# Weights cast inside the first tile: fp32 into SBUF, cast on VectorE and ScalarE, stored back as bf16

**Profile.** One profiled execution on the slowest core, in us unless ns is written; L12 is line 12 of the kernel. 1 busy time (PEld: TensorE's weight loads), 2 busy tenths in 40 slices (PEclk: granted clock), 3 DMA queues, 4 the chain that ended last, 5 costly groups with the idle time before them and its releaser, 6 DMA issues.

```text
span 1827.1 us, 29799 instructions; the slowest of 8 cores (1809.3 to 1827.1 us)
## 1 busy us (share of the span) xinstructions
PE 1499.3 (82%) x9440; PEld 715.6 (39%) x9440; DVE 646.6 (35%) x1032; ACT 662.9 (36%) x1160; POOL 393.0 (22%) x613
## 2 busy tenths in 40 slices
PE   0434003998999989998999899989999899989996
PEld 0111001453445434543454344544454345434442
DVE  1201000543434344434353334434343434342533
ACT  1201001543255334533454335432553245333531
POOL 0201000322132223222132203221322232220412
PEclk9867556999999999999999999999999999989998
DMA  6989999564965578565956396548655775549451
GB/s 112 149 150 146 123 110 179 191 219 122 220 206 186 162 202 237 168 190 159 263 156 202 114 237 215 204 138 232 191 190 157 209 230 173 184 149 269 128 179 52
DMA packets 172550, 324.57 MB, mean 178 GB/s; under 512 B 19568, under 2 KB 60656, under 8 KB 171632
## 3 DMA queue, kind: packets, MB, share of 16 engines
q1 hardware_dynamic: 171072, 297.37, 55.5%
q0 software_dynamic: 1328, 25.30, 12.1%
HBM read 322.20 MB, written 50.86 MB: 204 GB/s over the span
## 4 chain that ended last, share of the span: by engine, by line
PE 65%; issue 6%; SPq 6%; DVE 6%; DMA 6%; another core or an unknown queue 4%; POOL 4%; ACT 3%; DVEq 0%; POOLq 0%; ACTq 0%
PE ps_pb L212 33%; PE ps_pb L263 11%; PE ps_pb L360 6%; PE ps_pb L283 6%; PE ps_pb L379 4%; SPq L990 3%; DMA sb_wn<-w_b 2%; SPq L1014 2%; DMA sb_xa<-x 2%; DVE sb_big L764 2%; ACT sb_HP L502 2%; SPq L1006 1%; PE ps_pb L297 1%; POOL sb_sso L900 1%
## 5 line engine op out<-in xcount | busy, mean ns | idle before, releaser
L212 PE MATMUL ps_pb<-sb_hT,sb_wn 128*128 128x512 bf16 x3072 | 706.2, 386 | 85.4 <-DMA sb_wn<-w_b 46.0
L212 PEld LDWEIGHTS ps_pb<-sb_hT,sb_wn 128*128 128x128 bf16 x3072 | 301.3, 99 | 453.7 <-issue 120.2
L283 PE MATMUL ps_pb<-sb_big,sb_wn 128*32 128x512 bf16 x2048 | 128.9, 394 | 132.9 <-DMA sb_wn<-w_b 122.0
L263 PE MATMUL ps_pb<-sb_wn,sb_hT 128*128 128x512 bf16 x1024 | 227.5, 383 | 9.0 <-DVE sb_u L670 8.1
L263 PEld LDWEIGHTS ps_pb<-sb_wn,sb_hT 128*128 128x128 bf16 x1024 | 100.9, 99 | 133.0 <-issue 14.5
L283 PEld LDWEIGHTS ps_pb<-sb_big,sb_wn 128*32 128x32 bf16 x2048 | 61.5, 99 | 193.2 <-issue 150.9
L955 POOL TENSOR_TENSOR sb_U<-sb_U,sb_FP 128x512 f32<-128x512 f32 x32 | 42.6, 1361 | 386.1 <-DVE sb_FP L720 386.1
L906 POOL TENSOR_TENSOR sb_yb<-sb_FP 128x512 bf16<-128x512 f32 x64 | 81.0, 1266 | 207.6 <-DVE sb_FP L784 207.6
L360 PE MATMUL ps_pb<-sb_big,sb_wn 128*128 128x512 bf16 x512 | 121.1, 379 | 5.5 <-DVE sb_big L764 5.5
L716 DVE CAST sb_HP<-sb_U 128x512 bf16<-128x512 f32 x64 | 27.4, 428 | 269.0 <-ACT sb_U L557 269.0
L212 PE MATMUL ps_pb<-sb_big,sb_wn 128*128 128x512 bf16 x512 | 119.6, 379 | 0.0
(11 more groups left out here) (94 smaller groups left out, 1614.0 us busy)
## 6 DMA issues: line engine op xcount, KB each, us to landing
sb_wn<-w_b SPq DMA_DIRECT2D x768, 256.0 KB, 4.3
sb_big<-usc SPq DMA_DIRECT2D x256, 135.0 KB, 5.2
w_b<-w POOLq DMA_DIRECT2D x22, 1024.0 KB, 48.9
sb_xa<-x SPq DMA_DIRECT2D x32, 512.0 KB, 4.7
sb_U<-x SPq DMA_DIRECT2D x32, 512.0 KB, 5.6
out<-sb_U SPq DMA_DIRECT2D x32, 512.0 KB, 6.8
usc<-sb_u SPq DMA_DIRECT2D x64, 136.0 KB, 6.8
w_b<-w POOLq DMA_DIRECT2D x4, 512.0 KB, 19.6
```

Of the source, the lines that this page charges most:

```text
L212: i = e.matmul(pb[b][:], lhsT=wap[:, kc * 128:(kc + 1) * 128], rhs=src[:, kc, :], start=(kc == 0), stop=(kc == 7))
L263: i = e.matmul(pb[b][:], lhsT=hT[:, t % 2, kc, s * 128:(s + 1) * 128], rhs=wap[:, (kc % 2) * 512:(kc % 2) * 512 + 512], start=(kc == 0), s ...
L283: i = e.matmul(pb[b][32 * g:32 * g + 32, :], lhsT=wap[:, g * 256 + j * 32:g * 256 + j * 32 + 32], rhs=u4[:, c, g, 4 * j:4 * j + 512], star ...
```

**Old kernel.**

- time, median of 3 runs: 1827.37 us (1824.19 to 1829.91)
- the profiled execution: time / span of its slowest core: 1828.7 / 1827.1 us
- spans of the 8 cores: 1809.3 to 1827.1 us
- mean granted TensorE clock of a core: 0.934 to 0.941
- busy, share of the span: PE / DVE / ACT / POOL: 82% / 35% / 36% / 22%
- HBM read / written: 322.20 / 50.86 MB

**Task.**

```python
h = rms_norm(x, norm_g)                              # (B, S, 1024)
c_val, c_gate, c_z, q, k, v, g_lr, g_r, m_conv, m_gla = split(h @ w_in)
# branch A: GLU, causal depthwise convolution (31 taps), layer norm, silu, gate, projection
u = conv31(c_val * sigmoid(c_gate), conv_w) + conv_b
y_conv = (silu(layer_norm(u)) * silu(c_z)) @ w_conv_out
# branch B: gated linear attention in chunks, 4 heads, key width 128, value width 256
log_a = log_sigmoid(g_lr @ gate_w2 + gate_b) / 16
o = rms_norm(gla_chunked(q, k, v, log_a))
y_gla = (o * silu(g_r)) @ w_gla_out
# merge, output projection, residual, final norm
y = sigmoid(m_conv) * y_conv + sigmoid(m_gla) * y_gla
out = rms_norm(x + y @ w_out, final_g)
```

**Modification.** Tile 0 loads the 88 units other than the convolution's as fp32 into five staging buffers (`wf`). VectorE casts two of three and ScalarE one of three into `wn`; the program places each cast six units ahead of its use. All 96 units are stored from `wn` to `w_b` within tile 0. The convolution's 8 blocks are built on VectorE from a table of taps and a 32 x 32 identity. `wn` shrinks from 18 to 11 buffers; from tile 3 on the memory of `wf` serves as 10 more. Constants, casts of small weights, and the order of the first loads move too: x comes first, and all four row blocks of x have their own buffers in tile 0; the decay gate of tile 0 is computed behind the second GLU channel block.

```diff
-NR = 18
+NB = 11
+NS = 5
+LEAD = 6
+TE = 3
+EARLY = TE * N_U
+RING = [NB + i for i in range(2 * NS)] + [(EARLY + i) % NB for i in range(NB)]
...
+def stored_in(u):
+
+    return 0
...
+        self.fresh = [g < EARLY and not is_conv(g % N_U) and stored_in(g % N_U) >= g // N_U for g in range(n)]
+        self.built = [g < N_U and is_conv(g) for g in range(n)]
+        self.slot = [g % NB if g < EARLY else RING[(g - EARLY) % len(RING)] for g in range(n)]
+        self.keep = [g < EARLY and stored_in(g % N_U) == g // N_U for g in range(n)]
...
+                self.stage[g], self.stage_use[g] = k % NS, k // NS + 1
+                self.engine[g] = "A" if k % 3 == 2 else "D"
...
-        wn = sb("wn", [128, NR, 1024], BF16)
+        wn = sb("wn", [128, NB, 1024], BF16)
+        wf = sb("wf", [128, NS, 1024], F32)
+        wfb = wf[:].rearrange("p s t -> p (s t)").bitcast(BF16).rearrange("p (s t) -> p s t", s=2 * NS)
...
             for t in range(n_tiles):
                 more = t + 1 < n_tiles
                 banks([0, 1, 2, 3, 4, 5, 7])
                 for c in range(8):
                     glu(t, c)
+                    if t == 0 and c == 1:
+                        gate_in(0)
+                        gate_z(0)
...
+            def casts(t, uid):
+
+                while turn_cast["next"] < len(W.staged) and W.staged[turn_cast["next"]] <= t * N_U + uid + LEAD:
+                    g = W.staged[turn_cast["next"]]
+                    turn_cast["next"] += 1
+                    if W.engine[g] != "D":
+                        continue
+                    if W.prev[g] is not None:
+                        q.wait_ge(*unit_done(W.prev[g] // N_U, W.prev[g] % N_U))
+                    if W.stores_before[g]:
+                        q.wait_ge(s_ws[W.slot[g]], 16 * W.stores_before[g])
+                    q.wait_ge(s_wf[W.stage[g]], 16 * W.stage_use[g])
+                    e.tensor_copy(out=slot(g), in_=wf[:, W.stage[g], :]).then_inc(d_wc, 1)
+
+            def conv_weights(c):
+                q.wait_ge(c_cst, 16)
+                g = U_CONV(c)
...
+                e.tensor_tensor(out=slot(g).rearrange("p (k m) -> p k m", k=32),
+                                in0=taps[:, c, :].unsqueeze(2).to_broadcast([128, 32, 32]),
+                                in1=delta.unsqueeze(1).to_broadcast([128, 32, 32]), op=ALU.mult).then_inc(d_bc, 1)
...
-            e.dma_start(out=gw2[:], in_=gw2_d).then_inc(c_gw, 16)
-            casts(8)
+            constants()
             for s in range(4):
                 rsqrt_x(0, s)
-            casts(NR + 4)
+            small_weights()
...
+                at = t * N_U + uid
+                while loaded[0] < W.n and loaded[0] < at + (NB if loaded[0] < EARLY else len(RING)):
                     g = loaded[0]
...
                     loaded[0] += 1
+                    store_weights(at)
+                    if W.built[g]:
+                        continue
+                    if W.fresh[g]:
+                        k = W.staged.index(g)
+                        if k >= NS:
+                            q.wait_ge(*cast_done(W.staged[k - NS]))
+                        e.dma_start(out=wf[:, W.stage[g], :], in_=w_f[g % N_U]).then_inc(s_wf[W.stage[g]], 16)
+                        continue
...
+            def store_weights(at):
+                while stored[0] < min(at + 2, EARLY):
+                    g = stored[0]
+                    stored[0] += 1
+                    if W.keep[g]:
+                        if W.built[g]:
+                            q.wait_ge(d_bc, g - U_CONV(0) + 1)
+                        else:
+                            q.wait_ge(*cast_done(g))
+                        e.dma_start(out=w_b[g % N_U], in_=slot(g)).then_inc(s_ws[W.slot[g]], 16)
...
+            load_x(0, 0)
+            e.dma_start(out=FP[:, 8, 0:128], in_=cst_d[:, 0:128]).then_inc(c_id, 16)
             e.dma_start(out=pp[:], in_=pp_d).then_inc(c_pp, 16)
             e.dma_start(out=Gn[:], in_=ng_d.partition_broadcast(128)).then_inc(c_gn, 16)
+            load_x(0, 1)
+            load_weights(0, 2 - NB)
...
             for t in range(n_tiles):
                 more = t + 1 < n_tiles
                 for c in range(8):
-                    load_weights(t, U_CV(c))
+                    load_weights(t, U_CG(c))
                     store_u(t, c)
```

More of the change, by code:

```diff
@@ L36, with is_conv, __init__ @@
 N_U = 96
-CASTS = [(a, 2) for a in range(0, 8, 2)] + [(a, 4) for a in range(8, N_U, 4)]
+NB = 11
[4 more added lines that the diff above has]
+RING = [NB + i for i in range(2 * NS)] + [(EARLY + i) % NB for i in range(NB)]
+def is_conv(u):
+    return 24 <= u < 32
+def stored_in(u):
+    return 0
+class Weights:
+    def __init__(self, n_tiles):
+        n = n_tiles * N_U
+        self.n = n
+        self.fresh = [g < EARLY and not is_conv(g % N_U) and stored_in(g % N_U) >= g // N_U for g in range(n)]
+        self.built = [g < N_U and is_conv(g) for g in range(n)]
+        self.slot = [g % NB if g < EARLY else RING[(g - EARLY) % len(RING)] for g in range(n)]
+        self.keep = [g < EARLY and stored_in(g % N_U) == g // N_U for g in range(n)]
+        self.stage, self.stage_use, self.engine, self.cast = {}, {}, {}, {}
+        self.land, self.store_no, self.stores_before, self.prev = {}, {}, {}, {}
+        casts = {"D": 0, "A": 0}
+        landed, stored, last = {}, {}, {}
+        staged = []
+        for g in range(n):
+            sl = self.slot[g]
+            self.prev[g] = last.get(sl)
+            self.stores_before[g] = stored.get(sl, 0)
+            last[sl] = g
+            if self.fresh[g]:
+                k = len(staged)
+                self.stage[g], self.stage_use[g] = k % NS, k // NS + 1
+                self.engine[g] = "A" if k % 3 == 2 else "D"
+                casts[self.engine[g]] += 1
+                self.cast[g] = casts[self.engine[g]]
+                staged.append(g)
+            elif not self.built[g]:
+                landed[sl] = landed.get(sl, 0) + 1
+                self.land[g] = landed[sl]
+            if self.keep[g]:
+                stored[sl] = stored.get(sl, 0) + 1
+                self.store_no[g] = stored[sl]
+        self.staged = staged
+        self.stored_at = {g % N_U: g for g in range(n) if self.keep[g]}
 class Queue:
@@ L124, in build_nc, with slot @@
         pb = pb + [pb6, ps("pb7", [128, 512], F32)]
+        y4 = yb[:].rearrange("p (s a) t -> p s (a t)", s=4)
+        cst = sgr[:].rearrange("p s t -> p (s t)").bitcast(F32)
+        taps = cst[:, 1024:1280].rearrange("p (c k) -> p c k", c=8)
+        delta = cst[:, 1280:1312]
+        W = Weights(n_tiles)
+        def slot(g):
+            return wn[:, W.slot[g], :] if W.slot[g] < NB else wfb[:, W.slot[g] - NB, :]
         MU, RS = 8, 9
@@ L133, in u1v, with xin, x_landed @@
             return U1[:, 2 * s:2 * s + 2, :].rearrange("p a t -> p (a t)")
+        def xin(t, s):
+            return u1v(s) if t == 0 and s >= 2 else xa[:, s % 2, :]
+        def x_landed(t, s):
+            if t == 0 and s >= 2:
+                return s_x0[s - 2], 16
+            return s_xa[s % 2], 16 * (2 * t - 1 + s // 2 + 1) if t > 0 else 16
         p_xt, p_gi, p_gz, p_cg, p_cv, p_v = [sem("p_" + n) for n in ("xt", "gi", "gz", "cg", "cv", "v")]
@@ L143, in build_nc @@
         a_gr, a_kt, a_sqo, a_ot, a_cz, a_mc = [sem("a_" + n) for n in ("gr", "kt", "sqo", "ot", "cz", "mc")]
-        a_mg, a_sqf = [sem("a_" + n) for n in ("mg", "sqf")]
+        a_mg, a_sqf, a_wc = [sem("a_" + n) for n in ("mg", "sqf", "wc")]
         d_cst, d_hb, d_sc, d_sub, d_gar, d_u = [sem("d_" + n) for n in ("cst", "hb", "sc", "sub", "gar", "u")]
@@ L148, in build_nc @@
         d_T, d_on, d_cz, d_wco, d_wgo, d_add = [sem("d_" + n) for n in ("T", "on", "cz", "wco", "wgo", "add")]
-        d_fin = sem("d_fin")
+        d_fin, d_wc, d_bc = [sem("d_" + n) for n in ("fin", "wc", "bc")]
         g_x0, g_rx, g_ms, g_hi, g_hs, g_ln = [sem("g_" + n) for n in ("x0", "rx", "ms", "hi", "hs", "ln")]
         g_rbf, g_s0, g_rso, g_yb, g_f0, g_rf = [sem("g_" + n) for n in ("rbf", "s0", "rso", "yb", "f0", "rf")]
-        c_cst, c_pp, c_gn, c_gf, c_gw = [sem("c_" + n) for n in ("cst", "pp", "gn", "gf", "gw")]
-        s_cast = [sem("cn%d" % a) for a, _ in CASTS]
-        s_wn = [sem("wn%d" % i) for i in range(NR)]
+        g_cst = sem("g_cst")
+        c_id, c_cst, c_pp, c_gn, c_gf = [sem("c_" + n) for n in ("id", "cst", "pp", "gn", "gf")]
+        s_wn = [sem("wn%d" % i) for i in range(len(RING))]
+        s_wf = [sem("wf%d" % i) for i in range(NS)]
+        s_ws = [sem("ws%d" % i) for i in range(NB)]
+        s_x0 = [sem("x0%d" % i) for i in range(2)]
         s_xa = [sem("xa%d" % i) for i in range(2)]
@@ L184, in unit_done, with cast_done @@
             return p_wo, nth(t, 8, 4 * ((uid - 88) // 4) + 3)
+        def cast_done(g):
+            return (a_wc if W.engine[g] == "A" else d_wc), W.cast[g]
         def tensor_program(e):
@@ L524, in scalar_program @@
                 x_squares(0, s)
```

(125 more changed lines are left out.)

72 lines of the change are left out of this document (31 added, 41 removed).

**Effect.** Faster: a run takes 6.9% less time than it did.

The kernel takes 1702.64 us (median of four runs, 1698.2 to 1703.85) in place of 1827.17 us (median of four, the three of the table above and one more): ratio 0.9314, 95% interval 0.9291 to 0.9337. The profiled execution has a span of 1702.2 us (slowest core; the others from 1679.3).

The account below looks back on a forecast made before the run. The prediction took the casting queue to bound tile 0 before the change, and DMA transfers after it. 1827 - 125 (tile 0) + 5 (late loads) = 1707 us, 8 in 10 between 1655 and 1765 us; faster 0.92.

Parts of the forecast that it names:

- the casting queue: In tile 0, DRAM-to-DRAM casts bound the old kernel, taking 222 us of all 16 engines; the change removes them.
- The first term: Tile 0's end moves from about 443 us to 318 us, with DMA alone needing 282 to 314 us; 125 us gained.
- the casts would not bind: In tile 0, the 88 casts on VectorE and ScalarE take an estimated 75 us and do not bind.
- The second term: Tiles 1 and 2 have 11 weight buffers in place of 18; 5 us charged for late loads.
- The strongest way to the other side: Tile 0: one in-order queue, five staging buffers, DMA at 145 GB/s, 570 us; kernel near 1950 us; chance of slower 0.06.

**Why the prediction was right.**

The kernel took 1702.6 us in place of 1827.2. The forecast was 1707 us: 125 us gained in tile 0, 5 us lost to fewer weight buffers. The mechanism held, but that the sum came so close is luck: two errors of nearly the same size cancelled. Tile 0's end, read at the same add of the output projection in both kernels, moved from 443.5 to 294.4 us, 149 us and not 125; the rest of the span grew from 1383.6 to 1407.8 us, 24 us and not 5.

**The main cause: tile 0 is bound by the work of the DMA engines, and the change takes over a quarter of that work away from it.** Up to the gate matmul for tile 1 the engines worked 366 of 432.7 us before and 263 of 272.4 us after: of the 160 us, 103 are less work and 58 less idle time. Writing each weight store twice, with no further transfer, added 61 us of DMA work and 63 us to tile 0's median length, and 65 us of the kernel's 125 us gain were gone. Fetching the convolution's 4.2 MB rather than building its blocks from taps cost 15 us.

**Which work went.** The forecast said that the change removes the casting queue and the read-back, the loads of tile 0's weights from their bf16 copy. The DMA casts took 222 us of all 16 engines; the fp32 loads and bf16 stores in their place are worth an estimated 226 us. So the lasting gain of casting in SBUF is that the cast unit is already there. The HBM counter shows it: 29.2 MB fewer are read in the whole run, 25.2 of them the 96 units of tile 0, the rest the convolution's fp32 blocks, and as much is written as before. Over the whole run the engines' work fell by 71 us; the other 32 of the 103 us were moved out of tile 0, into tiles where the engines are busy 63 to 68% of the time. What each microsecond was for is worked out from bytes and rates; the doubled stores show the worth of a similar number of bytes, not of those reads. The Trainium skill, in "DMA: Bandwidth & Descriptors", section "SWDGE vs HWDGE vs iDMA", says that a cast within a DMA can be issued from GpSimd alone; the trace agrees in that all 26 casts are on GpSimd's queue.

**What the forecast left out.** It named the casting queue as the bound but not its order. Before, 13 casts were issued together at 161.5 us, and the queue that the convolution's copies need waited 64.5 us for small transfers behind them. With those casts paced in the old kernel the wait was 19.1 us and the kernel gained 33 us. Between the two kernels the engines' idle time up to the gate fell from 67 to 9 us; the pacing shows that order is part of that. That x is now loaded first was not run alone.

**The first term that was mis-sized: tile 0's end at 318 us.** It came from 282 to 314 us of DMA work for 83 MB, by the 293 and 263 GB/s of before, plus 10 us of start and waits of the in-order queue. The bytes were nearly right: 85 MB had moved by 294.4 us. The engines moved 303 GB/s while busy, 280 us of work, and start and waits added only 14 us: the engines were 88% busy already in the first 26 us, and 97% up to the gate. That the casts would not bind was right: a cast of 1024 columns took 765 ns on VectorE and 1053 ns on ScalarE, and both engines waited longer for loads than they cast.

**The second term: 5 us for 11 buffers in tiles 1 and 2.** Tile 1 took 219.8 us and tile 2 204.2 us (medians of the cores) in place of 195. With 21 buffers from tile 1 on they took 207.4 and 194.1 us and the kernel gained 22 us. So most of this loss is the ring's, four times what was charged. The remaining 12 us of tile 1 had no term in the forecast. With 21 buffers 9.8 us of them lie between the gate and the next tile's matmuls (34.4 us, 24.65 before): TensorE is busy 4.3 us longer at a granted clock of 0.77 against 0.92, and waits some 5.5 us, mostly for the casts of the last units. That is read from the trace; no run took these casts away.

**The strongest way to the other side** was that loads, casts, stores and copies, chained in one in-order queue, would slow the transfers to 145 GB/s. They ran at 294 GB/s over tile 0: with five staging buffers and casts six units ahead the engines were 97% busy. Fewer buffers or a shorter lead were not tried.

**What to carry to other kernels.**

Where weights are first brought in, count the DMA engines' work of each way that a weight travels, in bytes over the rate of the profile's queue rows: a pass that is saved was worth its time here where the engines were 97 to 99% busy. Taking more away paid less: with two thirds of the stores moved out of tile 0 the engines were 91% busy, 36 us less work shortened the tile by 26 us on one core, and the next two tiles gave 36 us back. Bulk transfers issued far ahead delay the small ones that are needed now; meter them by use. And look at what pays for the staging memory: here 11 buffers in place of 21 in two tiles cost 22 us that one constant gave back.

**What the runs showed of the hardware.**

DRAM-to-DRAM casts, fp32 to bf16, cost the DMA engines about as much work (222 us for 96 units, 25.3 MB written) as the fp32 loads and bf16 stores of 87 of these units (an estimated 226 us).

With all 8 cores in tile 0 and the engines 99% busy a core's DMA moved 304 GB/s. The Trainium skill, "DMA: Bandwidth & Descriptors", section "Specifications", gives about 358 GB/s as the HBM limit of one core, half of a stack's 716 GB/s; no run here reached it over tile 0, and none shows what takes the difference.

Before the change, one of the 136 KB stores of the GLU output took 119.8 us to land while casts were queued, against a median of 10.2 us (source line L1006, 60 to 320 us, kernel before):

```profile
DMA to landing us min/median/max: 6.7/10.2/119.8
```

The same page, section "SWDGE vs HWDGE vs iDMA", says that GpSimd's transfers and those of the hardware path feed different queues inside each DMA engine, and that the engine takes turns between them. In this trace such turns, if they were taken, did not keep a small transfer from waiting 119.8 us; no run separates why.
